# Moving POOL's first five convolution taps of each layer between the weight residues of the projection tiles before them

## The chip, the cores and the metric

The kernel runs on one core of a Trainium2 chip. A core has five engines that run side by side: PE (TensorE, matrix products), DVE (VectorE, element-wise work), ACT (ScalarE, functions of one operand), POOL (GpSimd, element-wise work here) and SP (SyncE, which here only issues transfers). Each engine works through its own list in the order in which the program wrote it; engines meet through semaphores alone. The metric is the time of one execution on the device in microseconds (us). Before the change it was 3003.86 us, the median of three runs (3000.55 to 3012.74).

## The reference

Two transformer towers of two layers each run one behind the other on 512 latent tokens of 1024 channels. All is in float32. The change touches the first tower, whose layers also carry 256 context tokens. Cut to what matters here, one layer of it computes:

```python
mx = split(silu(c) @ w_mod[l] + b_mod[l], 6)          # modulation, the same with c_ctx
zx = modulate(rms_norm(x, norm1_g[l]), mx[0], mx[1]) @ w_in[l]
fx, cqx, ckvx, krx, gx = split(zx, SPLITS)
# attention over 8 heads, from cqx (queries), ckvx (keys and values) and krx
def conformer_conv(zg, w_dw, b_dw, ln_g, ln_b, w_pw2):
    a, g = split(zg, 2)
    u = a * sigmoid(g)
    u = conv(u, w_dw, 31 taps, one filter per channel) + b_dw   # 256 channels
    u = silu(layer_norm(u, ln_g, ln_b))
    return u @ w_pw2
x = x + mx[2] * (concatenate([fourier_mix(fx), attention, conformer_conv(gx)]) @ w_o[l])
x = x + mx[5] * (square(relu(h @ w_mlp1[l])) @ w_mlp2[l])       # h: normed and modulated x
```

The depthwise convolution of 31 taps is what the change moves a part of. Layer 0 does it for the latents and the context, layer 1 for the latents alone.

## The kernel before, in words

**Weight stream.** Nearly all weights come as 346 tiles of 128 x 1024 floats, numbered through the whole program. SP loads tile n+4 once tile n has been split (`w_step`). ACT copies it to a rounded high part (`split`, line 651), POOL subtracts to get the low part (`w_low`, line 585), and PE does three products for each block: high by high, high by low, low by high. There are two slots for the high and two for the low parts, so parts n are made while PE works on tile n-1: both ACT and POOL wait until tile n-2 is done (`tile_done`). PE starts tile n when `lo_ready` says that its low part is there.

**One layer of the first tower.** The layer has ten tiles of the input projection (tiles 0 to 9 of the layer), then the mixers (Fourier, attention, convolution), then eight tiles of the output projection (10 to 17) and the MLP. DVE multiplies the convolution's input `u_pad` out of tiles 4 and 5 (`gated`, line 1962) and says so in `drained`. The 31 taps are done per half of the 256 channels. DVE does channel half 0: a tap is one multiply-add (L1950; L1948 is the first one). POOL does half 1: a tap is a product (L616) and an addition (L618), and the first tap is a product with a bias alone (L611). In layer 0 a POOL tap is done in two parts of 391 and 392 columns, in layer 1 it is one part of 512.

**Order on DVE.** In layer 0, DVE computes the modulation beside the input projection: for each 128 x 1024 tile of modulation weights two multiply-and-sum instructions (L1863, L1868) that read two tensors in SBUF; some of them stand behind `gated`. The tiles come through a ring of two. After them come DVE's early taps (14 in layer 0, 26 in layer 1) with the scaling of the queries in the middle of them (L1991), and only then the copies of the value projection out of PSUM (L1999), which PE waits for at L1324. The rest of DVE's taps stand inside the attention loop, whose units also need DVE for minima (L2035), weights (L2047) and rotations (L2022, L2023, L2026). Layer 1 has no modulation work in this place.

**Order on POOL.** It makes the low parts of all tiles up to tile 11 of the layer (the last two belong to the output projection), waits for `drained`, does all 31 taps, and goes on with the low parts. The layer norm behind the convolution is the only one that waits for the taps (`tapped`, line 1445), in unit 19 of 24 in layer 0 and in unit 12 of 16 in layer 1.

Of the kernel before, what the change touches and what calls it, by code (L numbers as in the profile page):

```python
# [40 lines left out]
TAPS = 31  # L41
# [28 lines left out]
IN_TILES, OUT_TILES = 10, 8  # L70
# [31 lines left out]
def two_towers(nc, a):  # L102
    ctx = ExitStack()
    with ctx:
# [109 lines left out]
        def V(name, i=0, n=1):  # L214
            return vec[:, VEC[name] + i:VEC[name] + i + n]
# [34 lines left out]
        def sem(name):  # L250
            return ctx.enter_context(nc.semaphore(name))
# [14 lines left out]
        drained = [sem("drained_even"), sem("drained_odd")]  # L266
# [114 lines left out]
        def projections(layer):  # L381

            keys = [("k", (0, 512)), ("k", (512, T))]
            queries = [("q", LAT)] + ([("q", CTX)] if layer == 0 else [])
            early = [(h, [x]) for h in range(2) for x in keys]
            seq = early + [(h, [x]) for h in range(2) for x in queries]
            before, behind = {}, {}
            per = len(plans[layer]) // HEADS
            for h in range(2, HEADS):
                at = (h - 1) * per - 2  # L390
                if layer == 0:
                    order = [(at, behind, queries[:1]), (at + 1, behind, keys[:1]),
                             (at + 2, behind, keys[1:] + queries[1:])]
                else:
                    order = [(at, behind, queries[:1]), (at + 1, before, keys[1:]),
                             (at + 1, behind, keys[:1])]
                for d, side, group in order:
                    side[d] = len(seq)
                    seq.append((h, group))
            ready = [max(n for n, (h, _) in enumerate(seq) if h == x) + 1 for x in range(HEADS)]  # L400
            roped = [min(n for n, (h, g) in enumerate(seq) if h == x and g[0] == ("q", LAT)) + 1
                     for x in range(HEADS)]
            return seq, before, behind, ready, roped

        def place_of(group, i):

            return sum(w(x) for _, x in group[:i])
# [171 lines left out]
        @block.gpsimd  # L579
        def _(pool):  # L580
            def w_low(n, j, free):
                pool.wait_ge(hi_ready, n + 1)
                if free:
                    pool.wait_ge(tile_done, n - 1)
                nc.gpsimd.tensor_tensor(wlo[:, (j % 2) * 1024:(j % 2 + 1) * 1024], raw3[:, j, :],  # L585
                                        whi[:, (j % 2) * 1024:(j % 2 + 1) * 1024].bitcast(F32),
                                        ALU.subtract).then_inc(lo_ready, 1)

            def w_lows(n0, n1):

                turns = (n1 - n0) // 4
                if turns >= 2:
                    with pool.Fori(0, turns) as i:
                        for j in range(4):
                            w_low(i * 4 + (n0 + j), (n0 + j) % 4, True)
                    n0 += 4 * turns
                for n in range(n0, n1):
                    w_low(n, n % 4, n >= 2)

            pooled = Chain(pool, g_chain)  # L600

            def tap(layer, k):

                x0 = NC_ + PAD if layer else 0
                parts = [(x0, CW)] if layer else [(0, CW // 2), (CW // 2, CW)]
                for a0, a1 in parts:
                    src = u_pad[:, 1, a0 + k:a1 + k]
                    wt = V("dw", (2 * layer + 1) * TAPS + k)
                    dst = conv[:, 1, a0:a1]
                    if k == 0:  # L610
                        pooled.mark(nc.gpsimd.tensor_scalar(dst, src, wt, V("bdw", 2 * layer + 1),  # L611
                                                            ALU.mult, ALU.add))
                        continue
                    pooled.wait()
                    prod = tap_scratch[:, 0:a1 - a0]
                    pooled.mark(nc.gpsimd.tensor_scalar(prod, src, wt, None, ALU.mult))  # L616
                    pooled.wait()
                    last = nc.gpsimd.tensor_tensor(dst, dst, prod, ALU.add)  # L618
                    if k == TAPS - 1 and a1 == CW:
                        last.then_inc(tapped, 1)  # L620
                    else:
                        pooled.mark(last)


            for n in range(2):
                w_low(n, n, False)
            n = 2
            for layer in (0, 1):

                end = N_IN[layer] + IN_TILES + 2  # L630
                w_lows(n, end)
                n = end

                for i in (0, 1):
                    pool.wait_ge(drained[i], (layer * (IN_TILES + OUT_TILES + 64) + IN_TILES) // 2)
                for k in range(TAPS):
                    tap(layer, k)
            w_lows(n, N_TILES)

# [2 lines left out]
        def _(act):  # L642
# [90 lines left out]
            for layer in (0, 1):  # L733
# [49 lines left out]
                units = plans[layer]  # L783
                n_units = len(units)
                seq, before, behind, _, _ = projections(layer)

                def proj_ev(n):
# [1865 lines left out]
```

## Time and profile before

| | |
|---|---|
| three runs | 3003.86, 3000.55, 3012.74 us |
| profiled execution, its own time | 3001.24 us |
| its span, first to last instruction | 2999.5 us |
| PE busy | 2787.2 us (93%) |
| DVE busy | 1689.6 us (56%) |
| ACT busy | 1086.8 us (36%) |
| POOL busy | 1116.7 us (37%) |
| POOL's low parts, L585 | 346 of 2516 ns in the mean |

The difference between an execution's time and its span is 1.7 us. Busy time is the union of an engine's instructions; PE's is close to the span, so the time before is mostly matrix products, and what a change can move is in the places where PE waits. All times in the rows below are counted from the start of the span.

### The profile page before, as it was taken

To read this page: it belongs to the slowest core of one execution; us is meant where nothing else is said; L and a number is where in the kernel's file an instruction comes from. 1 tells how busy PE (TensorE), PEld (TensorE's weight loads), DVE (VectorE), ACT (ScalarE), POOL (GpSimd) and SP (SyncE) were. 2 spreads that over 40 slices of the span, in tenths; PEclk is the share of its full clock that TensorE was granted. 3 is DMA by queue.
4 is the path that set the end of the run, shared out by engine and by line. 5 is a ranking of instruction groups with operands and counts; after the bars stand their busy time and mean duration, and the time that the engine had idled before them with its cause. 6 is when DMAs were issued, how large, how long until landed. Compare 5 with 4: busy or idle time off the path is not lost.

```text
span 2999.5 us, 38747 instructions
## 1 busy us (share of the span) xinstructions
PE 2787.2 (93%) x14156; PEld 2209.9 (74%) x14156; DVE 1689.6 (56%) x2358; ACT 1086.8 (36%) x1732; POOL 1116.7 (37%) x533
## 2 busy tenths in 40 slices
PE   6979998999999988999999898899999999899998
PEld 3735587888888754678888687567788779688886
DVE  3947787544536556685667653764653652543133
ACT  3215633121212324632233422573333434343242
POOL 1399122323333268044444221003444434344443
PEclk8989999999999999999999998899999999999999
DMA  6500033323323220044444221001553532223332
GB/s 272 201 3 1 1 130 124 128 97 113 112 98 126 91 99 1 1 148 154 175 168 147 84 64 43 1 1 50 184 181 115 188 130 92 77 86 96 98 98 70
DMA packets 82408, 303.63 MB, mean 101 GB/s; under 512 B 9072, under 2 KB 10608, under 8 KB 81392
## 3 DMA queue, kind: packets, MB, share of 16 engines
q1 hardware_dynamic: 82000, 298.43, 28.9%
q10 hardware_dynamic: 288, 3.55, 0.3%
q8 instruction: 82, 1.34, 0.2%
q14 instruction: 38, 0.31, 0.0%
HBM read 299.84 MB, written 2.10 MB: 101 GB/s over the span
## 4 chain that ended last, share of the span: by engine, by line
PE 52%; DVE 8%; ACT 3%; issue 2%; DVEq 0%; POOL 0%; ACTq 0%; POOLq 0%
PE psum L1698 12%; PE psum L1519 10%; PE psum L1209 8%; PE psum L1719 8%; PE psum L1248 3%; PE psum L1606 2%; PE psum L1229 1%; PE psum L1405 1%; DVE mixer_space L1950 1%; PE psum L1621 1%; PE psum L1639 1%; DVE modulation L1879 1%; PE psum L1584 1%; PE psum L1435 1%; DVE mod_w L1868 0%
## 5 line engine op out<-in xcount | busy, mean ns | idle before, releaser
L585 POOL TENSOR_TENSOR w_lo<-w_raw,w_hi 128x1024 fp32r<-128x1024 f32 x346 | 870.4, 2516 | 1841.7 <-ACT w_hi L651 1841.7
L651 ACT ACTIVATE w_hi<-w_raw 128x1024 fp32r<-128x1024 f32 x346 | 367.0, 1061 | 1291.9 <-PE psum L1519 554.6
L1849 DVE SCALAR_TENSOR_TENSOR residual<-psum,modulation,residual 128x512 f32<-128x512 f32 (+1 forms) x168 | 111.6, 684 | 379.5 <-PE psum L1519 192.6
L1868 DVE CUSTOM_DVE_ANT_0 mod_w<-mod_w,conditions 128x1024 f32<-128x1024 f32 x176 | 284.2, 1615 | 4.4
L1698 PE MATMUL psum<-in_hi,w_hi 128*128 128x512 f32 x672 | 262.6, 391 | 8.5 <-DVE small_w L2346 7.5
L1698 PE MATMUL psum<-in_hi,w_lo 128*128 128x512 f32 x672 | 261.5, 389 | 0.0
L1698 PE MATMUL psum<-in_lo,w_hi 128*128 128x512 f32 x672 | 261.5, 389 | 0.0
L1209 PE MATMUL psum<-in_hi,w_hi 128*128 128x512 f32 (+1 forms) x704 | 239.2, 379 | 7.5 <-DVE in_lo L2405 4.2
L1209 PE MATMUL psum<-in_hi,w_lo 128*128 128x512 f32 (+1 forms) x704 | 231.2, 367 | 0.0
L1519 PE MATMUL psum<-hidden_hi,w_hi 128*128 128x512 f32 (+1 forms) x768 | 230.2, 354 | 1.0 <-DVE hidden_lo L2133 0.7
L1209 PE MATMUL psum<-in_lo,w_hi 128*128 128x512 f32 (+1 forms) x704 | 230.4, 366 | 0.0
L1519 PE MATMUL psum<-hidden_lo,w_hi 128*128 128x512 f32 (+1 forms) x768 | 229.6, 353 | 0.0
L1519 PE MATMUL psum<-hidden_hi,w_lo 128*128 128x512 f32 (+1 forms) x768 | 229.5, 353 | 0.0
L1519 PE MATMUL psum<-in_hi,w_hi 128*128 128x256 f32 (+1 forms) x720 | 215.4, 354 | 1.0 <-POOL w_lo L585 1.0
L1519 PE MATMUL psum<-in_hi,w_lo 128*128 128x256 f32 (+1 forms) x720 | 215.2, 353 | 0.0
L1519 PE MATMUL psum<-in_lo,w_hi 128*128 128x256 f32 (+1 forms) x720 | 215.2, 353 | 0.0
L1863 DVE CUSTOM_DVE_ANT_0 product_scratch<-mod_w,conditions 128x1024 bf16<-128x1024 f32 x128 | 177.7, 1388 | 5.7 <-DMA mod_w<-mods_dram 5.4
L2341 DVE SCALAR_TENSOR_TENSOR small_w<-psum,vectors,small_w 128x511 f32<-128x511 f32 x88 | 66.0, 750 | 177.9 <-ACT small_w L1112 172.1
L1519 PEld LDWEIGHTS psum<-hidden_hi,w_hi 128*128 128x128 f32 x768 | 144.3, 188 | 23.5 <-DVE hidden_lo L2133 3.1
L1209 PEld LDWEIGHTS psum<-in_hi,w_hi 128*128 128x128 f32 x704 | 133.2, 190 | 38.0 <-issue 12.8
L1519 PEld LDWEIGHTS psum<-hidden_hi,w_lo 128*128 128x128 f32 x768 | 144.3, 188 | 20.5
L1519 PEld LDWEIGHTS psum<-hidden_lo,w_hi 128*128 128x128 f32 x768 | 144.3, 188 | 20.3
(263 smaller groups left out, 5464.1 us busy)
## 6 DMA issues: line engine op xcount, KB each, us to landing
w_raw<-stream_dram SPq DMA_DIRECT2D x346, 512.0 KB, 4.1
mod_w<-mods_dram SPq DMA_DIRECT2D x176, 512.0 KB, 3.5
mixer_space<-first_mods_dram SPq DMA_DIRECT2D x12, 512.0 KB, 15.1
small_w<-small_w_dram SPq DMA_DIRECT2D x2, 2048.0 KB, 12.3
in_hi_space<-dft_x_dram SPq DMA_DIRECT2D x2, 2048.0 KB, 8.9
residual<-tokens_dram ACTq DMA_DIRECT2D x1, 3072.0 KB, 11.3
in_lo_space<-first_mods_dram SPq DMA_DIRECT2D x4, 512.0 KB, 15.4
conditions<-conditions_dram SPq DMA_DIRECT2D x2, 1024.0 KB, 10.2
```

The lines of the kernel that those rows point to most:

```text
L585: nc.gpsimd.tensor_tensor(wlo[:, (j % 2) * 1024:(j % 2 + 1) * 1024], raw3[:, j, :], whi[:, (j % 2) * 1024:(j % 2 + 1) * 1024].bitcast(F32) ...
L651: nc.scalar.activation(whi[:, (j % 2) * 1024:(j % 2 + 1) * 1024], raw3[:, j, :], ACT.Copy).then_inc(hi_ready, 1)
L1209: mm = pe.matmul(bank(2 * (t % 2) + b, c1=s1 - s0), wt[:, j % 2, k, :], x(k, s0, s1), start=(k == 0 and wt is whi3 and x is rhs_hi), stop= ...
L1248: mm = pe.matmul(bank(b0 + tok // 2, c0=256 * (tok % 2), c1=256 * (tok % 2) + 256), x[:, kk, xs], wt[:, k, :], start=(kk == 0 and q == 0 a ...
L1519: mm = pe.matmul(bank(2 * (t % 2) + b, c1=s1 - s0), wt[:, n % 2, k, :], x[:, k, s0:s1], start=(k == 0 and q == 0), stop=(k == 7 and q == 2))
L1606: mm = pe.matmul(bank(2 * side + b, c1=384), pr["q"][side], pr["k"][side][:, 384 * b:384 * b + 384], start=True, stop=True)
L1698: mm = pe.matmul(bank(2 * (t % 2) + 1), wt[:, n % 2, k, :], x[:, k, NC_:T], start=(k == 0 and q == 0), stop=(k == 7 and q == 2))
L1719: mm = pe.matmul(bank(2 * (t % 2) + 1), wt[:, n % 2, block_no % 8, :], x[:, k, :], start=(k == 0 and q == 0), stop=(k == kk - 1 and q == 2))
L1849: last = nc.vector.scalar_tensor_tensor(res3[:, m, s0:s1], bank(2 * (t % 2) + b, c1=s1 - s0), M(block_, chunk, m, 1 - b), res3[:, m, s0:s1 ...
L1863: nc.vector.tensor_tensor_reduce(rtmp_b, w_tile, cvec[:, D:2 * D], 1.0, 0.0, ALU.mult, ALU.add, dots[:, MOD_GROUP + q:MOD_GROUP + q + 1]). ...
L1868: nc.vector.tensor_tensor_reduce(w_tile, w_tile, cvec[:, 0:D], 1.0, 0.0, ALU.mult, ALU.add, dots[:, q:q + 1]).then_inc(mod_done, 1)
L2341: side = nc.vector.scalar_tensor_tensor(x[:, 1:NX], bank(2 * (t % 2) + 1, c1=NX - 1), vec[:, bass.ds(i * 4 + col, 1)], x[:, 1:NX], ALU.mul ...
```

## The change

In both layers of the first tower, POOL stops its run of low parts five tiles earlier, waits there for the convolution's input, and then does a low part and a tap in turn, five times. The remaining 26 taps follow as before. The wait on `drained` asks for tiles 0 to 5 of the layer where it had asked for tiles 0 to 9. The loop over four low parts in layer 0 becomes five single instructions. The instructions on all other engines are the same ones in the same order.

```diff
                 end = N_IN[layer] + IN_TILES + 2
-                w_lows(n, end)
+                w_lows(n, end - 5)
+                for i in (0, 1):
+                    pool.wait_ge(drained[i], (layer * (IN_TILES + OUT_TILES + 64) + 6) // 2)
+                for k in range(5):
+                    w_low(end - 5 + k, (end - 5 + k) % 4, True)
+                    tap(layer, k)
                 n = end
-
-                for i in (0, 1):
-                    pool.wait_ge(drained[i], (layer * (IN_TILES + OUT_TILES + 64) + IN_TILES) // 2)
-                for k in range(TAPS):
+                for k in range(5, TAPS):
                     tap(layer, k)
```

POOL's list in layer 0 before, from the last two low parts (tiles 10 and 11) on; `mixer_space` holds the convolution's input, output and scratch:

```order
L585 TENSOR_TENSOR w_lo<-w_raw,w_hi 128x1024 [waits tile_done,w_hi_ready] x2
L611 TENSOR_SCALAR mixer_space<-mixer_space,vectors 128x391 [waits drained_odd,drained_even]
L611 TENSOR_SCALAR mixer_space<-mixer_space,vectors 128x392
L616 TENSOR_SCALAR mixer_space<-mixer_space,vectors 128x391 [waits pool_chain]
L618 TENSOR_TENSOR mixer_space<-mixer_space 128x391 [waits pool_chain]
```

The same place now, from the low part of tile 7 on to that of tile 9:

```order
L585 TENSOR_TENSOR w_lo<-w_raw,w_hi 128x1024 [waits w_hi_ready,tile_done,drained_odd,drained_even]
L611 TENSOR_SCALAR mixer_space<-mixer_space,vectors 128x391
L611 TENSOR_SCALAR mixer_space<-mixer_space,vectors 128x392
L585 TENSOR_TENSOR w_lo<-w_raw,w_hi 128x1024 [waits tile_done,w_hi_ready]
L616 TENSOR_SCALAR mixer_space<-mixer_space,vectors 128x391 [waits pool_chain]
L618 TENSOR_TENSOR mixer_space<-mixer_space 128x391 [waits pool_chain]
L616 TENSOR_SCALAR mixer_space<-mixer_space,vectors 128x392 [waits pool_chain]
L618 TENSOR_TENSOR mixer_space<-mixer_space 128x392 [waits pool_chain]
L585 TENSOR_TENSOR w_lo<-w_raw,w_hi 128x1024 [waits tile_done,w_hi_ready]
```

The wait for the convolution's input now stands on the low part of tile 7, and the first tap behind that low part; the second tap has moved in front of the low part of tile 9, and so on.

POOL's list in layer 1 now, from the low part of tile 7 to that of tile 9:

```order
L585 TENSOR_TENSOR w_lo<-w_raw,w_hi 128x1024 [waits w_hi_ready,tile_done,drained_odd,drained_even]
L611 TENSOR_SCALAR mixer_space<-mixer_space,vectors 128x512
L585 TENSOR_TENSOR w_lo<-w_raw,w_hi 128x1024 [waits tile_done,w_hi_ready]
L616 TENSOR_SCALAR mixer_space<-mixer_space,vectors 128x512 [waits pool_chain]
L618 TENSOR_TENSOR mixer_space<-mixer_space 128x512 [waits pool_chain]
L585 TENSOR_TENSOR w_lo<-w_raw,w_hi 128x1024 [waits tile_done,w_hi_ready]
```

It is the same shape with one product and one addition for a tap. Before, L611 stood here behind the low part of tile 11.

## Rows read from the trace of the kernel before

**Rows 1.** The page's first part: busy time, share, instructions of each engine.
```profile
PE 2787.2 (93%) x14156; PEld 2209.9 (74%) x14156; DVE 1689.6 (56%) x2358; ACT 1086.8 (36%) x1732; POOL 1116.7 (37%) x533
```

**Rows 2.** Waits of PE, whole span: total us, times, longest us.
```profile
PE psum L1324 <- DVE mixer_space L1999: 28.4, 2, 18.3
...
PE psum L1698 <- POOL w_lo L585: 1.0, 1, 1.0
```

**Rows 3.** POOL in time order, layer 0: start us, us, instruction, [idle before].
```profile
106.06 3.01 POOL L585 TENSOR_TENSOR w_lo<-w_raw,w_hi 128x1024 fp32r<-128x1024 f32 x1 [5.06 <-ACT w_hi L651]
...
142.29 2.34 POOL L585 TENSOR_TENSOR w_lo<-w_raw,w_hi 128x1024 fp32r<-128x1024 f32 x1 [7.53 <-ACT w_hi L651]
144.71 2.67 POOL L611 TENSOR_SCALAR mixer_space<-mixer_space,vectors 128x391 f32<-128x391 f32 x2
...
149.42 1.02 POOL L618 TENSOR_TENSOR mixer_space<-mixer_space 128x391 f32<-128x391 f32 x1
150.55 1.86 POOL L616 TENSOR_SCALAR mixer_space<-mixer_space,vectors 128x392 f32<-128x392 f32 x1
...
307.14 1.26 POOL L616 TENSOR_SCALAR mixer_space<-mixer_space,vectors 128x392 f32<-128x392 f32 x1
308.49 1.01 POOL L618 TENSOR_TENSOR mixer_space<-mixer_space 128x392 f32<-128x392 f32 x1
```

**Rows 4.** DVE in time order, layer 0.
```profile
106.87 3.29 DVE L1868 CUSTOM_DVE_ANT_0 mod_w<-mod_w,conditions 128x1024 f32<-128x1024 f32 x1
...
110.09 1.01 DVE L1962 TENSOR_TENSOR mixer_space<-psum,mixer_space 128x256 f32<-128x256 f32 x2
...
121.68 1.23 DVE L1863 CUSTOM_DVE_ANT_0 product_scratch<-mod_w,conditions 128x1024 bf16<-128x1024 f32 x1 [1.07 <-DMA mod_w<-mods_dram]
...
138.17 13.10 DVE L1950 SCALAR_TENSOR_TENSOR mixer_space<-mixer_space,vectors 128x783 f32<-128x783 f32 x9
...
160.35 1.28 DVE L1999 COPY mixer_space<-psum 128x512 f32<-128x512 f32 x2
```

**Rows 5.** DVE's taps (L1950) in four windows: length, busy (count), clock, DMA.
```profile
138.10:142.40 4.30, 4.12 (x4) 1.00 0.51 144
154.20:160.40 6.20, 6.06 (x4) 0.50 0.00 0
1069.65:1072.02 2.37, 2.26 (x3) 1.00 0.70 221
1094.54:1098.10 3.56, 3.45 (x3) 0.50 1.03 437
```

**Rows 6.** Three heads of layer 0's attention: busy us (count) of every engine.
```profile
256.93:277.46 20.53, 18.37 (x116) 11.27 (x116) 17.57 (x30) 11.82 (x31) 19.26 (x15) 1.00 0.00 1
277.46:299.37 21.91, 18.42 (x116) 11.27 (x116) 17.44 (x29) 12.51 (x31) 20.45 (x17) 1.00 0.00 1
...
320.05:338.30 18.25, 18.09 (x120) 11.34 (x116) 14.72 (x31) 12.22 (x32) 0.00 (x0) 1.00 0.00 1
```

**Rows 7.** POOL in time order, layer 1.
```profile
1077.46 2.93 POOL L585 TENSOR_TENSOR w_lo<-w_raw,w_hi 128x1024 fp32r<-128x1024 f32 x1 [3.03 <-ACT w_hi L651]
...
1092.79 1.20 POOL L611 TENSOR_SCALAR mixer_space<-mixer_space,vectors 128x512 f32<-128x512 f32 x1
1094.08 1.87 POOL L616 TENSOR_SCALAR mixer_space<-mixer_space,vectors 128x512 f32<-128x512 f32 x1
1096.04 1.49 POOL L618 TENSOR_TENSOR mixer_space<-mixer_space 128x512 f32<-128x512 f32 x1
```

**Rows 8.** DVE in time order, layer 1.
```profile
1066.76 22.51 DVE L1950 SCALAR_TENSOR_TENSOR mixer_space<-mixer_space,vectors 128x512 f32<-128x512 f32 x18
```

**Rows 9.** PE in time order, layer 1: the value projection.
```profile
1100.62 5.69 PE L1324 MATMUL psum<-small_w,mixer_space 128*128 128x512 f32 x8 [10.06 <-DVE mixer_space L1999]
```

**Rows 10.** Four units of layer 1's attention with POOL's taps, four without.
```profile
1160.00:1189.00 29.00, 28.71 (x193) 18.54 (x192) 24.38 (x41) 20.28 (x45) 27.45 (x18) 1.00 0.00 1
1196.10:1224.80 28.70, 28.70 (x193) 18.48 (x192) 20.84 (x41) 19.79 (x44) 0.00 (x0) 1.00 0.00 1
```

## The prediction

> **What bounds the kernel now.** I read the busy times first: PE works 93% of the span [rows 1], so only places where PE waits can give or take time. The list of PE's waits says who ends them. POOL hardly ever does: the row shown is 1.0 us, and PE never waits for the end of POOL's taps. The largest entry is the value projection (L1324), which waits 28.4 us in two pieces for DVE's copies L1999, 18.3 us in layer 0 [rows 2] and 10.06 us in layer 1 [rows 9]. So ahead of the attention of each layer the engine that sets the time is DVE. Read in order of time, DVE has no pause there: modulation, 9 early taps, the query scaling, 4 more taps, and the copies at 160.35 us [rows 4]; in layer 1, 18 taps in a row from 1066.76 us [rows 8], one every 0.79 us but for the low parts. The third view is POOL beside it. Before the change POOL idles 5.06 to 7.53 us ahead of each low part in layer 0 and starts its taps at 144.71 us [rows 3]; in layer 1 it idles some 3.0 us per tile [rows 7]. The change fills these gaps. The question is thus what POOL's taps do to DVE, which is bound there, and what their earlier end gives back.
>
> **How the two engines hinder each other.** DVE's modulation instructions take 1.23 us alone (the row at 121.68), and 3.29 us where one it starts 0.8 us into a low part of POOL (106.06 to 109.07): it stands still until POOL has ended [rows 3, 4]. DVE's taps take 4.30/4 = 1.075 us each while POOL idles and 6.20/4 = 1.55 us each beside POOL's taps in layer 0; in layer 1, 2.37/3 = 0.79 and 3.56/3 = 1.18 us [rows 5]. POOL is slowed too, L616 from 1.26 to 1.86 us [rows 3].
> What one POOL part (product and addition) costs DVE: in layer 0 a part takes 1.02 + 0.11 + 1.86 + 0.08 = 3.07 us [rows 3], in which DVE gets 3.07/1.55 = 1.98 taps done, worth 1.98 x 1.075 = 2.13 us of free running. Loss 0.94 us. In layer 1 a part takes 1.87 + 0.09 + 1.49 + 0.10 = 3.55 us [rows 7]; loss 3.55 x (1 - 0.79/1.18) = 1.17 us. It is about the length of the addition alone (1.02 and 1.27 to 1.49 us), so the product costs DVE little.
> The Trainium skill says more ("SBUF — State Buffer", section "SBUF: two separate sides"): a DVE instruction with two SBUF inputs and a GpSimd instruction exclude each other for the whole of it, and the loser blocks fully. For low parts and additions the trace agrees (3.29 us against 1.23); for the product it does not, as the loss of 0.94 us per part is below the 2.27 us that product and addition would make together. By the page the sum would be the slow rival's below.
>
> **Layer 0, the loss.** Taps 0 to 3 move ahead of the low part of tile 11, that is ahead of 142.29 us; tap 4 now starts where tap 0 did, 144.7 us. Moved beside DVE's modulation and first taps are two products of tap 0 and six parts. Cost to DVE: 6 x 0.94 = 5.6, and for the two lone products an estimate of 0.3 each (a third of a part), together 6.2 us. Against that, DVE waits for modulation weights before, 1.07 us at 121.68 [rows 4] and once more for about as long, pauses that soak up delay: 2.2 us. The four low parts still block it once each; that of tile 7 does so after `gated` instead of before, which is even. Left: 4.0 us. That is 4.0/1.075 = 3.7 of the taps that DVE did freely before 142.4 us; they now fall into the contended time, where one takes 1.55 us: 5.7 us. The copies come at 166 us instead of 160.35, and PE behind them, since its wait of 18.3 us has no cover of its own. The granted clock is already at its lower level, 0.50, in this wait [rows 5], so a longer wait costs no second fall of the clock.
> The added wait: the low part of tile 7 waits for `drained`, given at 111.1 us by L1962 (in fact near 109, as the block at 106.87 goes away), where it ran at 106.06. It then ends by 112.6 us. Queued behind it are tap 0 and the next low parts, and SP's next load. PE wants tile 7 at about 113.4 us: a tile lasts about 8.4 us (idle of 5.06 and a low part of 3 to 3.4 us, as POOL follows PE), and the low part at 106.06 began one copy of ACT after the end of tile 5, near 105 us. A tap of 6.1 us in a gap of 5 to 6 us makes the next low part up to 1 us late; PE needs it only some 4 us after its usual end. Cost zero; if that cover were gone, 1 us per tile that the 18.3 us wait would still hide.
>
> **Layer 0, the return.** POOL is 2.67 + 3 x 6.14 = 21.1 us ahead, so its last addition, at 308.49 us [rows 3], moves to about 288 us, while attention starts 5.7 us later: 26.8 us of attention lose their disturbance. A head takes 20.53 and 21.91 us with POOL's taps, 21.2 in the mean, and 18.25 without, DVE's busy time falling from 17.5 to 14.7 [rows 6]. That is 14% of 26.8 = 3.8 us (11% to 17%: 3.0 to 4.5). Net for layer 0: +1.9 us.
>
> **Layer 1.** The gaps are 3.0 us, a tap needs 1.2 us (tap 0) and then 3.55. Tap 0 fits; taps 1, 2, 3 each push the next low part by some 0.6 us, and tap 4 starts at 1092.8 us as tap 0 did. Only the low part of tile 9 could be urgent (before: 1077.46 to 1080.39); the next tile takes over about 1082, so 0.6 us is covered, and else by the 10.06 us of [rows 9]. DVE loses 3 x 1.17 + 0.35 (tap 0, by the same third) = 3.9 us, with no pauses to soak it up [rows 8]. That is 3.9/0.79 = 4.9 taps, each done at 1.18 us later: 5.8 us. The return is small: four units take 29.0 us with POOL and 28.7 without, PE being busy all the time in both [rows 10], so 17.7 us of earlier end give 0.2 us. Net +5.6 us.
> Nothing else moves. The end of the taps is not waited for, and SP, ACT, PE and DVE keep their lists.
>
> **Sum.** +5.7 - 3.8 + 5.8 - 0.2 = +7.5 us, on the profiled execution's 3001.24 us (span 2999.5 and 1.7 around it): 3008.7, say 3009 us. This execution lies 2.6 us below the median of the runs, 3003.86; from that median it would be 3011.
>
> **Bounds.** Not shown is a POOL product beside DVE's L1863 and L1868. From below: it costs them nothing and the additions 1.0 us, with all pauses soaking (some 3 us): layer 0 costs 6 x 1.0 - 3 = 3 us, at 1.55/1.075 of it 4.3, with a return of 4.5: 0; layer 1 at 3 x 1.0, times 1.18/0.79, 4.5. Sum +4, and down to 0 if the contended stretch compresses less than computed. From above it is a full block, below. I take the value measured on DVE's taps, which is the nearest row.
>
> **Rivals.**
> 1. Slower by over 0.5%: the product blocks DVE for its full length as well. Then a moved part costs 1.26 + 1.01 = 2.27 us in layer 0 [rows 3]; 6 x 2.27 + 2.6 (tap 0) - 2.2 = 14.0 us, less 3.8 returned; layer 1, three parts of 1.56 + 1.27 = 2.83 and tap 0 at 1.2: 9.7 us. Sum about +20, 3021 us. It decides from a loss of some 1.7 us per part. For it: a modulation instruction is longer than a tap and may be hit by both. Against: the rate of 1.98 taps per part. Chance 0.10.
> 2. The loss and the return are equal: POOL's work hinders DVE the same wherever it stands, and DVE sets the pace in both places. Layer 0 then ends at 0, layer 1 loses 2 us or less: 3001 to 3003 us. For it: DVE's busy time falls with POOL's in the attention of layer 0. Against: in layer 1 PE is busy throughout, so nothing can be given back there. Chance 0.17.
> 3. The taps starve PE of low parts in the input projection, since a tap is longer than the gap. By the row of 1.0 us and two tiles per layer, up to 4 us; but PE then waits shorter at L1324, so it changes nothing: same time as the forecast. Chance 0.03 that it adds: 3013.
> The forecast itself has 0.70.
>
> **Numbers.** Likeliest 3009 us. The range reaches down to rival 2 and up into rival 1 and the spread of the runs before (12 us): 3000 to 3019. Measured differences under 0.5% (15 us) are hard to tell from no change; slower by more than that is rival 1 and a little of the top end, 0.11; faster by more needs 15 us that no wait offers to POOL, 0.02; within it 0.87.
>
> **What would show it.** In the trace after: L1863 and L1868 above 1.23 us beside L618, without pauses for DMA; first L1999 in layer 0 near 166 us and in layer 1 near 1106 less what layer 0 moved; the two waits at L1324 together near 40 us where they were 28.4; POOL's last addition in layer 0 near 288 us; waits of PE for POOL still about 1 us. If the waits at L1324 grow by less than 5 us, the loss per part is wrong; if heads behind 288 us are not near 18.25 us, the return is wrong.

## The result and the profile after

The changed kernel took 3017.47 us in the median of nine runs (3007.99 to 3022.86), the kernel before 3000.55 us in nine runs beside it (2999.0 to 3012.74): ratio 1.0051, 95% interval 1.0033 to 1.0068, or +15 us by the ratio (16.9 between the medians). Timed again (e1) it was 3011.84 us in eleven runs against 3001.59 in 34: ratio 1.0026 (1.0010 to 1.0041), or +7.8 us by the ratio (10.3 between the medians). The forecast of 3009 us had +7.5 for the change. Both medians lie in its range of 3000 to 3019. The profiled execution took 3007.99 us, span 3006.2, which is 6.7 us over the span before.

In the code after, every line behind the edit has a number two higher (L1326 is the value projection, L1952 DVE's tap, L2001 the copy, L1964 the gate). First the page's busy times, to be held against [rows 1]:

```profile
PE 2784.9 (93%) x14156; PEld 2206.9 (73%) x14156; DVE 1694.4 (56%) x2358; ACT 1086.8 (36%) x1732; POOL 1125.2 (37%) x533
```

PE works as long as before in a longer span. Its waits (total us, times, longest), against [rows 2]:

```profile
PE psum L1326 <- DVE mixer_space L2001: 38.3, 2, 22.2
...
PE psum L1700 <- POOL w_lo L585: 1.0, 1, 1.0
```

The two waits for the copies grew from 28.4 to 38.3 us, and no wait for POOL was added. POOL in time order in layer 0 (start, us, instruction, [idle before]), against [rows 3]:

```profile
108.70 2.39 POOL L585 TENSOR_TENSOR w_lo<-w_raw,w_hi 128x1024 fp32r<-128x1024 f32 x1 [9.44 <-DVE mixer_space L1964]
111.07 4.33 POOL L611 TENSOR_SCALAR mixer_space<-mixer_space,vectors 128x391 f32<-128x391 f32 x2
115.37 3.36 POOL L585 TENSOR_TENSOR w_lo<-w_raw,w_hi 128x1024 fp32r<-128x1024 f32 x1
118.71 2.25 POOL L616 TENSOR_SCALAR mixer_space<-mixer_space,vectors 128x391 f32<-128x391 f32 x1
121.04 1.20 POOL L618 TENSOR_TENSOR mixer_space<-mixer_space 128x391 f32<-128x391 f32 x1
122.34 2.12 POOL L616 TENSOR_SCALAR mixer_space<-mixer_space,vectors 128x392 f32<-128x392 f32 x1
...
129.04 3.32 POOL L616 TENSOR_SCALAR mixer_space<-mixer_space,vectors 128x391 f32<-128x391 f32 x1
...
145.41 3.07 POOL L585 TENSOR_TENSOR w_lo<-w_raw,w_hi 128x1024 fp32r<-128x1024 f32 x1
148.47 2.00 POOL L616 TENSOR_SCALAR mixer_space<-mixer_space,vectors 128x391 f32<-128x391 f32 x1
...
293.98 1.19 POOL L618 TENSOR_TENSOR mixer_space<-mixer_space 128x392 f32<-128x392 f32 x1
```

The new wait stands in the 9.44 us. From there on POOL has no pause, and everything takes longer beside DVE's modulation: the two products of tap 0 take 4.33 us where they took 2.67, L616 up to 3.32 us where it took 1.86. So the low part of tile 11 starts at 145.41 us and not at 142.29. DVE in the same place, against [rows 4]:

```profile
106.39 1.23 DVE L1870 CUSTOM_DVE_ANT_0 mod_w<-mod_w,conditions 128x1024 f32<-128x1024 f32 x1
...
107.55 1.01 DVE L1964 TENSOR_TENSOR mixer_space<-psum,mixer_space 128x256 f32<-128x256 f32 x2
...
119.85 1.49 DVE L1870 CUSTOM_DVE_ANT_0 mod_w<-mod_w,conditions 128x1024 f32<-128x1024 f32 x1
...
121.27 2.05 DVE L1865 CUSTOM_DVE_ANT_0 product_scratch<-mod_w,conditions 128x1024 bf16<-128x1024 f32 x1
...
126.86 3.29 DVE L1870 CUSTOM_DVE_ANT_0 mod_w<-mod_w,conditions 128x1024 f32<-128x1024 f32 x1
...
133.77 1.23 DVE L1865 CUSTOM_DVE_ANT_0 product_scratch<-mod_w,conditions 128x1024 bf16<-128x1024 f32 x1 [1.02 <-DMA mod_w<-mods_dram]
...
137.50 2.66 DVE L1950 TENSOR_SCALAR mixer_space<-mixer_space,vectors 128x783 f32<-128x783 f32 x1
140.19 15.25 DVE L1952 SCALAR_TENSOR_TENSOR mixer_space<-mixer_space,vectors 128x783 f32<-128x783 f32 x9
...
157.55 6.12 DVE L1952 SCALAR_TENSOR_TENSOR mixer_space<-mixer_space,vectors 128x783 f32<-128x783 f32 x4
163.59 1.27 DVE L2001 COPY mixer_space<-psum 128x512 f32<-128x512 f32 x2
```

What one modulation instruction takes beside each kind of POOL's work can be read here. Alone it takes 1.23 us. Begun inside a product (119.85, within 118.71 to 120.96) it takes 1.49. Begun just after the start of an addition (121.27, behind 121.04) it takes 2.05, with the next product beside its second half. Beside a low part it takes 3.29. The pause for weights is still there, 1.02 us. The gate comes at 107.55 us instead of 110.09, since the low part of tile 7 no longer blocks DVE ahead of it. The first tap starts at 137.50 us, as before (137.44), so DVE has lost these 2.5 us in the modulation. It loses 4 more up to the query scaling: nine taps take 15.25 us instead of 13.10, and the first tap (L1950) 2.66 us instead of 0.69, as it now meets a low part. The scaling and the last four taps give 1 us of it back. The copies begin at 163.59 us, 3.2 us later than before; measured from the low part of tile 5, as below, it is 3.9 us.

Three heads of layer 0's attention (window, length, then busy us and count of PE, PE's weight load, DVE, ACT and POOL, then granted clock, DMA), against [rows 6]:

```profile
281.76:302.16 20.40, 18.32 (x116) 11.27 (x116) 15.94 (x29) 11.65 (x31) 12.60 (x10) 1.00 0.00 1
302.16:320.66 18.50, 18.04 (x118) 11.27 (x116) 14.91 (x31) 12.10 (x30) 0.00 (x0) 1.00 0.01 1
320.66:338.90 18.24, 18.08 (x120) 11.34 (x116) 14.71 (x31) 12.21 (x32) 0.00 (x0) 1.00 0.00 0
```

The second head shown is free of POOL now and takes 18.50 us. In layer 1 the gate and the copies on DVE, a stretch of POOL from tap 1 to tap 2, and PE's wait, against [rows 7 to 9]:

```profile
1065.36 0.69 DVE L1964 TENSOR_TENSOR mixer_space<-psum,mixer_space 128x512 f32<-128x512 f32 x1 [4.75 <-PE psum L1211]
...
1066.74 28.68 DVE L1952 SCALAR_TENSOR_TENSOR mixer_space<-mixer_space,vectors 128x512 f32<-128x512 f32 x18
...
1105.88 1.27 DVE L2001 COPY mixer_space<-psum 128x512 f32<-128x512 f32 x2
```

```profile
1076.76 1.53 POOL L618 TENSOR_TENSOR mixer_space<-mixer_space 128x512 f32<-128x512 f32 x1
1078.24 2.84 POOL L585 TENSOR_TENSOR w_lo<-w_raw,w_hi 128x1024 fp32r<-128x1024 f32 x1
1081.07 2.00 POOL L616 TENSOR_SCALAR mixer_space<-mixer_space,vectors 128x512 f32<-128x512 f32 x1
```

```profile
1106.61 1.22 PE L1326 MATMUL psum<-small_w,mixer_space 128*128 128x512 f32 x1 [16.07 <-DVE mixer_space L2001]
```

The same 18 taps took 22.51 us before [rows 8] and take 28.68 now, and PE's wait grew from 10.06 [rows 9] to 16.07 us. Three single taps of the 18 show the prices here: begun while POOL idles (1070.32 to 1072.03), begun inside a product (1074.67 to 1076.67), and begun inside an addition (1076.76 to 1078.29):

```profile
1071.68 0.75 DVE L1952 SCALAR_TENSOR_TENSOR mixer_space<-mixer_space,vectors 128x512 f32<-128x512 f32 x1
...
1075.27 1.06 DVE L1952 SCALAR_TENSOR_TENSOR mixer_space<-mixer_space,vectors 128x512 f32<-128x512 f32 x1
...
1077.16 1.67 DVE L1952 SCALAR_TENSOR_TENSOR mixer_space<-mixer_space,vectors 128x512 f32<-128x512 f32 x1
```

A product of 2.00 us slows the tap by 0.3 us, an addition of 1.53 us holds it up by 0.9.

**Where the time went.** Cut at instructions that every kernel has, the executions compare as in this table (us): (1) low part of tile 5 to the first copy of layer 0; (2) to the low part of tile 12, that is the mixers; (3) to the end of the last gate of layer 1, that is the output projection, the MLP and the next input projection; (4) to the first copy of layer 1; (5) to the first low part behind the mixers of layer 1; (6) the rest.

| traced execution | (1) | (2) | (3) | (4) | (5) | (6) |
|---|---|---|---|---|---|---|
| before | 72.65 | 237.49 | 668.24 | 33.81 | 175.83 | 1723.75 |
| before, again (e9) | 72.86 | 241.93 | 678.46 | 33.80 | 175.87 | 1723.74 |
| changed | 76.55 | 234.92 | 667.54 | 39.83 | 176.43 | 1723.89 |
| changed, again (e1) | 76.83 | 239.31 | 668.18 | 39.83 | 177.08 | 1720.90 |
| changed, again (e10) | 76.49 | 234.64 | 677.91 | 39.82 | 176.36 | 1723.99 |
| layer 0 only (e2) | 76.85 | 239.56 | 678.35 | 33.79 | 175.84 | 1723.90 |
| layer 1 only (e3) | 73.05 | 237.73 | 667.93 | 39.83 | 176.37 | 1723.86 |
| wait moved only (e5) | 73.34 | 237.57 | 667.50 | 33.82 | 175.86 | 1721.00 |
| products only (e6) | 72.23 | 234.77 | 667.50 | 35.94 | 176.68 | 1720.92 |
| additions only (e7) | 76.88 | 234.38 | 678.12 | 39.23 | 176.08 | 1721.65 |
| taps after copies (e4) | 67.94 | 237.83 | 667.43 | 31.93 | 176.63 | 1721.18 |
| the same, again (e12) | 68.40 | 240.80 | 668.43 | 31.94 | 176.68 | 1721.43 |
| 22 early taps (e8) | 67.98 | 241.95 | 667.76 | 28.65 | 180.54 | 1724.02 |
| 24 early taps (e11) | 68.44 | 242.43 | 668.30 | 30.23 | 178.90 | 1724.44 |

Three columns have two outcomes. Column (3) is 668 or 678 us, in the kernel before and in the changed one alike. Column (6) is about 1721 or 1724 us over all the kernels; the changed one shows both, the two executions of before 1724 alone. Column (2) is some 4.4 us shorter or longer in each order: 237.5 and 241.9 before, 234.8 and 239.4 changed. Taken like with like, the change is (1) +3.9, (2) -2.6, (4) +6.0, (5) +0.6 (+1.2 in e1): +7.9 us. The two profiled spans differ by less, 6.7 us: the low part of tile 5 began 0.7 us earlier (87.0 against 87.7 us), column (3) is 0.7 shorter, and column (6) 0.1 longer.

### The profile page after: what moved, and what is told of

Its sections match the earlier page's. It is cut to its first block, busy times and chain, and to the rows that moved or that the text cites. A ratio compares the mean times of both kernels' runs of the same rounds, so it can differ in the third digit from the quotient of the medians.

```text
span 3006.2 us, 38726 instructions
## 1 busy us (share of the span) xinstructions
PE 2784.9 (93%) x14156; PEld 2206.9 (73%) x14156; DVE 1694.4 (56%) x2358; ACT 1086.8 (36%) x1732; POOL 1125.2 (37%) x533
## 4 chain that ended last, share of the span: by engine, by line
PE 52%; DVE 8%; ACT 3%; issue 2%; DVEq 0%; POOL 0%; ACTq 0%; POOLq 0%
PE psum L1700 12%; PE psum L1521 10%; PE psum L1211 8%; PE psum L1721 8%; PE psum L1250 3%; PE psum L1608 2%; PE psum L1407 1%; DVE mixer_space L1952 1%; PE psum L1231 1%; PE psum L1623 1%; PE psum L1641 1%; DVE modulation L1881 1%; PE psum L1437 1%; PE psum L1423 1%; PE psum L1586 1%
```

## The experiments

**e1, the changed kernel again.** 

> The changed kernel once more, to catch a second execution in a trace, since its nine times lie in two groups (3008 us twice, 3017 to 3023 seven times) and the one trace is of the first. Theory A (DVE held up by POOL's taps ahead of the value copies, and nothing else): whatever this execution's time, the first value copy stands near 163.6 us and 1105.9 us, and the extra 10 us of a slow one lie in a stretch where TensorE's granted clock is lower than in the trace at hand. Rival B (the interleaving itself has a second outcome, a collision of a tap with a low part that comes out otherwise): the copies then stand some 5 us later in a layer.

Measured: 3011.84 against 3001.59 us, 1.0026 (1.0010 to 1.0041). The eleven runs are seven of 3006.18 to 3012.39 and four of 3016.15 to 3018.9; those of before are 22 of 2996.57 to 3003.85 and 12 of 3009.19 to 3014.3. Both kernels have two groups, and the lower of the changed one lies some 9 us above the lower of before (medians 3009.9 and 3000.7), the upper some 6 us above the upper. So the change costs some 6 to 9 us in either group.

The trace is of a run of 3010.01 us, in the lower group, so it could not show the extra 10 us. It has the first copy of layer 0 at 162.92 us as expected, but that of layer 1 at 1110.25, 4.4 us later than 1105.9. That is not a collision in layer 1: column (4) is 39.83 again, and the 4.4 us are the longer outcome of column (2), which before has too (e9). In this stretch Theory A's sign, a lower granted clock, is there. PE in column (2) as a whole and in 3.2 us of it, some 134 us behind the first copy in both (window, length, busy and count, granted clock, DMA share, GB/s), in the changed kernel's first trace and in e1:

```profile
163.59:398.51 234.92, 210.90 (x1113) 0.94 0.00 1
297.70:300.90 3.20, 2.53 (x11) 1.00 0.00 0
```

```profile
162.92:402.23 239.31, 213.93 (x1113) 0.92 0.00 1
297.00:300.20 3.20, 3.20 (x14) 0.50 0.00 0
```

In e1 a piece of the attention runs at the clock's lower level (0.50, that is 1.2 GHz) where the shorter outcome has 1.00; e2 has the same piece. The mean of the stretch is 0.94 in before, changed and e10 (short), 0.93 in e9 and 0.92 in e1 and e2 (long). What is lost to the lower level, 0.08 x 239.3 against 0.06 x 234.9, grew by some 5 us in e1, and by some 3 in e9 reckoned the same way (an estimate, as the means have two digits). That is of the size of the 4.4 us, but what makes the clock fall there in some executions was not found.

**e2 and e3, the change in one layer alone.**

```diff
+                if layer == 0:          # e3: layer == 1
+                    w_lows(n, end - 5)
+                    ...                 # wait, and five times low part and tap, as changed
+                else:
                     w_lows(n, end)
                     ...                 # as before
```

> Taps 0 to 4 interleaved in layer 0 alone, layer 1 as before. Theory A: value copies of layer 0 3 us later, attention gives it back, end of layer 0 within 1 us of before: 3000 to 3003 us. Rival B (a second outcome of the whole program, not tied to layer 1): a part of the runs lies 10 us higher.

> Taps 0 to 4 interleaved in layer 1 alone, layer 0 as before. Theory A: copies 6.0 us later and nothing given back, so 6.6 us over before, 3006 to 3008 us. Rival C (the loss needs both layers, by the phase in which layer 1 begins): under 2 us.

Measured: e2 3001.82 us, 0.9995 (0.9980 to 1.0011); e3 3008.25 us, 1.0022 (1.0008 to 1.0037). Layer 0 gives no difference that can be measured, layer 1 gives +6.6 us, so Rival C falls. The upper group is there in both (4 of 12 runs of e2 above 3006 us, 2 of 12 of e3 above 3019), as in the kernel before. The first copies of value (L2009 in these two) in layer 1 in e3 and in layer 0 in e2:

```profile
1105.24 1.27 DVE L2009 COPY mixer_space<-psum 128x512 f32<-128x512 f32 x2
```

```profile
162.92 1.27 DVE L2009 COPY mixer_space<-psum 128x512 f32<-128x512 f32 x2
```

By the table each kernel reproduces the changed columns of its own layer (76.85 and 39.83) and the old ones of the other (33.79 and 73.05). The layers add.

**e5, the wait moved and no tap.**

```diff
-                w_lows(n, end)
-                n = end
-
+                w_lows(n, end - 5)
                 for i in (0, 1):
-                    pool.wait_ge(drained[i], (layer * (IN_TILES + OUT_TILES + 64) + IN_TILES) // 2)
+                    pool.wait_ge(drained[i], (layer * (IN_TILES + OUT_TILES + 64) + 6) // 2)
+                w_lows(end - 5, end)
+                n = end
                 for k in range(TAPS):
```

> Only the wait for the convolution's input stands ahead of the low part of tile 7; all 31 taps stay behind the low part of tile 11. Theory A (the taps cost, not the wait): value copies as before, 160.35 and 1099.88 us within a microsecond, and a time within 2 us of before. Rival (the moved wait delays the low parts and, by SP's load behind them, the modulation): copies of layer 0 some 2 us later or more.

Measured: 3002.26 against 3007.27 us as medians; their two groups were mixed otherwise in these runs (13 of the 23 runs of before lay above 3006), so the ratio is the thing to read: 0.9998 (0.9983 to 1.0012). DVE in layer 1, gate and copy:

```profile
1064.93 0.69 DVE L1962 TENSOR_TENSOR mixer_space<-psum,mixer_space 128x512 f32<-128x512 f32 x1 [4.75 <-PE psum L1209]
...
1099.45 1.28 DVE L1999 COPY mixer_space<-psum 128x512 f32<-128x512 f32 x2
```

In layer 1 the wait costs nothing: column (4) stays at 33.82. In layer 0 the first copy stands at 160.56 us (160.35 before), and column (1), 73.34, is 0.3 to 0.7 us over the three executions with before's order there (72.65, 72.86, 73.05), so the wait has at most 0.7 of the 3.9 us. What costs time is the taps themselves.

**e6 and e7, products or additions alone in taps 1 to 3.**

```diff
+                    if only != "add":
                         pooled.mark(nc.gpsimd.tensor_scalar(prod, src, wt, None, ALU.mult))
                         pooled.wait()
+                    if only == "product":
+                        continue
...
-                    tap(layer, k)
+                    tap(layer, k, "product" if k in (1, 2, 3) else None)    # e7: "add"
```

> As changed, but taps 1 to 3 of each layer do their product alone; the additions of these taps are left out of the computation. In layer 1, where DVE has 7 us of room and no transfers in between, the changed kernel has its first value copy 6.0 us later than before. Theory A (the addition holds DVE up, the product only a little): 1.5 to 2.5 us later than before. Rival (both block DVE for their whole length, 1.56 and 1.27 us): 3.5 us or more.

> As changed, but taps 1 to 3 of each layer do their addition alone; their products are left out of the computation (the scratch is zeroed once before). Theory A: most of the 6.0 us stays in layer 1, 4 to 5 us. Rival (both block for their length): about 3 us, less than for the products alone.

e7 also clears the scratch once, ahead of tap 0. One execution each, 2995.15 and 3013.19 us; column (3) is short in e6 and long in e7, so these times say nothing of the change and the stretches have to be read. The gate and the first copy of layer 1 on DVE, in e6 and then in e7:

```profile
1059.15 0.69 DVE L1967 TENSOR_TENSOR mixer_space<-psum,mixer_space 128x512 f32<-128x512 f32 x1 [4.75 <-PE psum L1214]
...
1095.78 1.28 DVE L2004 COPY mixer_space<-psum 128x512 f32<-128x512 f32 x2
```

```profile
1073.76 0.69 DVE L1968 TENSOR_TENSOR mixer_space<-psum,mixer_space 128x512 f32<-128x512 f32 x1 [4.75 <-PE psum L1215]
...
1113.68 1.28 DVE L2005 COPY mixer_space<-psum 128x512 f32<-128x512 f32 x2
```

From the end of the gate to the copy it is 35.94 and 39.23 us, where before has 33.81 and the changed kernel 39.83. So with products alone 2.1 of the 6.0 us are there, with additions alone 5.4. In layer 0 (column 1) the products give -0.4 and the additions +4.2, where the whole change gives +3.9. The two parts don't add (2.1 + 5.4 is more than 6.0; why was not shown), but the addition is by far the larger. It is so though the 5.4 us lie above the 4 to 5 expected. In both kernels the product of tap 0 and all of tap 4 are in place too, and the columns hold them.

**e4 and e12, the other direction: all taps behind DVE's copies.** If POOL beside DVE ahead of the copies is the cost, the kernel before pays a part of it as well.

```diff
                 for i in (0, 1):
                     pool.wait_ge(drained[i], (layer * (IN_TILES + OUT_TILES + 64) + IN_TILES) // 2)
+                pool.wait_ge(m1[layer]["v_cp"], 1)
                 for k in range(TAPS):
```

> The order of before, and POOL starts its taps only when DVE has done the first value copy. Theory A: DVE's last early taps run undisturbed, 9 of them in layer 0 at 1.07 instead of 1.5 us (-4 us) and 7 in layer 1 (-2 us); attention of layer 0 keeps POOL's taps for 12 us longer (+1.7 us), layer 1 is bound by PE there: 4 to 5 us faster than before, 2996 us. Rival (POOL hinders DVE equally wherever its taps stand): same as before; if the taps' end becomes the limit of the layer norm, slower.

> The kernel whose POOL taps wait for the first value copy, with DVE's 26 early taps, timed a second time. By the stretches of its first trace it is 5.6 us shorter than before: 4.8 us in layer 0 ahead of the copies and 1.9 us in layer 1, less 1.1 us given up in the attention stretches. Theory A: the time of its fast runs is 0.1 to 0.3% below before. Rival (what the stretches save is lost by a more frequent slow MLP of layer 0): no difference.

Measured: e4 2997.02 us, 0.9990 (0.9974 to 1.0005); e12 2997.75 against 3001.55 us, 0.9989 (0.9976 to 1.0002). DVE in layer 0 of e4, the last tap and the copy, and PE's waits:

```profile
151.84 1.03 DVE L1950 SCALAR_TENSOR_TENSOR mixer_space<-mixer_space,vectors 128x783 f32<-128x783 f32 x1
152.79 1.28 DVE L1999 COPY mixer_space<-psum 128x512 f32<-128x512 f32 x2
```

```profile
PE psum L1324 <- DVE mixer_space L1999: 22.6, 2, 14.4
```

The copies of layer 0 come 4.7 us earlier from the low part of tile 5, those of layer 1 1.9 us earlier, and the wait at L1324 falls from 28.4 to 22.6 us. Against it stand +0.3 us in column (2) and +0.8 in column (5). That makes -5.5 us in the stretches; the timings show some -3 us by their ratios, and each interval reaches just over 1.000, so that the gain in time is likely but not shown. The return in column (2) was expected at 1.7 us and is 0.3.

**e8 and e11, the same with fewer early taps in layer 1.**

```diff
-        EARLY_TAPS = (14, 26)
+        EARLY_TAPS = (14, 22)           # e11: (14, 24)
...
+                pool.wait_ge(m1[layer]["v_cp"], 1)
```

> POOL's taps behind the first value copy as in the faster kernel, and in layer 1 DVE does 22 instead of 26 taps ahead of the copies, the other 4 in the attention, where PE is busy throughout. Theory A (the copies are what DVE owes PE there, and attention of layer 1 has room on DVE): the copies come 4 x 0.79 = 3.2 us earlier than with 26, and 2 to 3 us of it stay: 2994 to 2995 us. Rival (DVE has no room in attention while POOL's taps run): no gain over the kernel with 26, 2997 us.

> POOL's taps behind the first value copy, and 24 early taps of DVE in layer 1. With 26 the stretch from gate to first low part of the MLP came 1.1 us shorter than before, with 22 it came 0.4 us shorter. Theory A with a limited room on DVE in the attention: an optimum between, 1 to 2 us shorter. Rival (DVE is the bound in the first half of the attention as well, so each tap costs the same on both sides): 1.1 us or less.

Measured: e8 2998.61 us, 0.9979 (0.9965 to 0.9992); e11 2995.68 us, 0.9966 (0.9948 to 0.9985). They beat the kernel before, but beside runs of before of which most fell in its upper group (13 of 23 and 8 of 13), so that the ratios may flatter them. DVE in layer 1 of e8:

```profile
1064.36 0.69 DVE L1962 TENSOR_TENSOR mixer_space<-psum,mixer_space 128x512 f32<-128x512 f32 x1 [4.75 <-PE psum L1209]
...
1093.71 1.28 DVE L1999 COPY mixer_space<-psum 128x512 f32<-128x512 f32 x2
```

Column (4) falls by 5.2 (e8) and 3.6 us (e11), and column (5) rises by 4.7 and 3.1: the taps left for later come back in the attention nearly in full. By the stretches layer 1 gains 0.5 us in both, and 1.1 us with all 26 early taps (e4: -1.9 + 0.8). Column (2), in its longer outcome in both, is that of e9 (241.9). So the rival holds in both: shifting DVE's early taps gains nothing over the kernel with 26. By the stretches, what pays is to hold POOL back until the copies.

**e9 and e10, before and changed traced once more, side by side.** 

> The kernel before once more, for a second trace. Two stretches came out in two ways in the traces so far: from the first value copy of layer 0 to the first low part behind the mixers (237.5 us in all traces with before's order there; 234.9 or 239.4 with the interleaved order), and the MLP of layer 0 (606 or 616 us). Theory D (both are properties of an execution and not of the change): before shows 616 us in about a third of its executions. Rival: it always takes 606 us, and the 10 us belong to changed orders.

> The changed kernel a third time. Layer 1 takes 39.8 us again from the gate to the first value copy, whatever the rest does. Theory D: its time is 3007 us plus 4.4 us if the attention stretch of layer 0 takes 239.4 us instead of 234.9, plus 10 us if the MLP of layer 0 takes 616 us. Rival (a further, unlocated outcome): the time doesn't add up from these.

Measured: 3013.67 and 3017.97 us, one execution each. Both have 678 us in column (3), so in e9 the rival falls; "a third of its executions" can't be told from one. e9 also shows the longer outcome of column (2), which no trace with before's order had shown. e10 adds up as expected: 3007 and 10 for column (3), with column (2) short, is 3017. PE in 500 to 1000 us (length, busy and count, granted clock, DMA share, GB/s), which is the MLP of layer 0, in before, e9 and e10:

```profile
500.00:1000.00 500.00, 500.00 (x2887) 1.00 0.33 115
```

```profile
500.00:1000.00 500.00, 500.00 (x2832) 1.00 0.33 114
```

```profile
500.00:1000.00 500.00, 500.00 (x2833) 1.00 0.32 113
```

PE has 1.9% fewer products on record in the same time, as the stretch is 1.5% longer, at the full granted clock (its upper level, 2.4 GHz) and without a pause. The extra time is spread evenly: from the low part of tile 22 to that of tile 82 a tile takes 8.32 us in before and 8.48 in e9. So here it is not a lower granted clock, as Theory A of e1 had it. The kernel before does this in e9, so it is not the change's doing.

## Why the prediction was right, and where it was not

**The bound.** Right. PE's waits for the copies grew by 9.9 us (38.3 less 28.4; about 12 were forecast) and account for the loss of 3.9 + 6.0 us in columns (1) and (4).

**Layer 0, the loss: 5.7 us forecast, 3.9 measured.** The step "6 x 0.94 = 5.6, ... together 6.2 us", of which 2.2 were taken off for pauses, failed in two ways that partly cancel. The pauses did not go (0.91 and 1.02 us are still there): DVE waits for the weights' transfer as before, and the 2.2 us taken off were not there to take. And a part of POOL was taken at 3.07 us, though in the modulation one begins at 118.71 and the next at 122.34 us, 3.63 later. So POOL did fewer additions ahead of 142.3 us than forecast, five of the six parts, and the low part of tile 11 came 3.1 us later. The four parts beside the modulation also cost less than 0.94 us each: what DVE's instructions took beyond their time alone, low parts left out, is some 0.6 to 0.7 us for a part (the two lone products took 0.35 and 0.26, near the 0.3 named). Counted in taps, DVE had done four of its nine at 142.46 us before and one and a half now: 2.5 were displaced and not 3.7, which at 1.55 us each is 3.9 us. The clause that the blocking by tile 7's low part "is even" held: the gate came 2.5 us earlier, and that block is paid behind it.

**Layer 0, the return: 3.8 forecast, 2.6 measured.** The rate was right and the overlap was not. POOL's last addition ends at 295.17 us against 309.50, 14.3 us earlier and not 21.1. Tap 4 starts 16.8 us earlier (148.47 against 165.22), since POOL was slower ahead of it; another 2.4 us go from there to the end, where its first five products still stand beside DVE's taps (1.86 to 2.00 us each, against 1.26 to 1.28 behind the copies). With copies 3.2 us later that is 17.5 us of attention freed; at the forecast's 14% it gives 2.5, and the table has 2.6. The freed head takes 18.50 us, near the 18.25 named. The net of layer 0 is +1.3 us (forecast +1.9). e2 finds no difference within -6 to +3 us.

**Layer 1: +5.8 forecast, +6.0 measured;** e3 gives +6.6 (+2.4 to +11). The steps hold too: tap 4 begins at 1093.76 us (1092.8 forecast). The return was forecast at 0.2 us and is none: column (5) is 0.6 us longer. Why is open; e6 and e7, with fewer instructions of POOL's, have +0.85 and +0.25.

**Wait and starvation.** The forecast of zero for the moved wait holds in layer 1 and within 0.7 us in layer 0 (e5), and PE waits for POOL 1.0 us, as before.

**The rivals.** Rival 1 (the product blocks DVE as well, +20 us) falls: DVE's instructions take 1.49 against 1.23 us and 1.06 against 0.75 beside a product, and e6 has +2.1 and -0.4 us. The full block by which it was priced is what low parts (3.29 us against 1.23) and, nearly, additions (2.05) do, as the page "SBUF — State Buffer" (section "SBUF: two separate sides") of the Trainium skill has it; for products, which read one SBUF tensor, the trace differs from it. Rival 2 (loss and return equal) fell for layer 1 by e3, and for layer 0 it is nearly true: +1.3 us can't be told from nothing. Rival 3 fell by the row of waits.

**The median.** The sum, +7.9 us by stretches and +7.8 by e1, is as forecast (+7.5). That it is so close is in part luck: layer 0's loss was forecast 1.8 us too large and its return 1.2 too large, and the return of layer 1, 0.2 forecast, was a loss of 0.6. The first timing showed +15, and its ratio of 1.0051 lies just beyond the 0.5% above which the forecast saw 0.11; the second, 1.0026, is on the side that it gave 0.87. In the first, 7 of the 9 runs of the changed kernel lay at 3016.91 us or more and 1 of 9 of before at 3012.74; in e1 it was 4 of 11 and 12 of 34. The spread of some 10 us is that of column (3), seen in e9 too. That its shares differed by chance fits these numbers but was not shown; what decides between 668 and 678 us stays open, and of the two lengths of column (2) only the lower granted clock in the longer one is known, not what sets it off.

## What to carry to other kernels

An idle engine's gap is not free if the bound engine shares something with it: before moving work into it, read from the trace how long the bound engine's instructions take beside each kind of that work. Here an addition of two SBUF tensors on POOL held up one of DVE's taps by 0.9 us and a product with a column scalar by 0.3; with additions alone in three taps the stretch of layer 1 grew by 5.4 us, with products alone by 2.1. Work of POOL's is cheap where PE sets the pace (layer 1's attention had it at 0.3 us in 29 [rows 10]) and dear ahead of a copy for which PE waits. DVE's own work is another matter: the early taps that were moved into layer 1's attention came back there nearly in full (5.2 us gained, 4.7 lost in e8).

## What the runs showed that was not expected

The stretch of column (3), with the MLP of layer 0, takes 668 or 678 us in an execution of whichever kernel; its MLP has PE busy throughout and the granted clock at 1.00 in both (500 to 1000 us). If the runs above 3006 us are those with the longer one, it is in 12 of 34, 13 of 23, 8 of 13 and 7 of 17 runs of the kernel before. A comparison of two kernels to within 0.3% needs enough runs on both sides to hold both outcomes in like shares, or traces cut at instructions common to both.

An operation with a single tensor in SBUF was held up as well: DVE's first tap (L1950 after, 128x783) took 2.66 us at 137.50, right behind the start of a low part, where DVE's row of before reads:

```profile
137.44 0.69 DVE L1948 TENSOR_SCALAR mixer_space<-mixer_space,vectors 128x783 f32<-128x783 f32 x1
```

And POOL yields too: its L616 took 3.32 us at 129.04, begun while DVE's instruction of 126.86 was still running, against 1.26 alone [rows 3].
